# Column pieces of 512, 512 and 26 instead of 350, 350 and 350 in the projections of a decoder step

### Which function is being tuned?

```python
xn = _rmsnorm(x, p['norm1_g'])
z = jnp.einsum('btd,de->bte', xn, p['w_in'])
...
rg_x, rg_y, q, k, v, g_lr, g_out, m_a, m_b = jnp.split(z, split_points, axis=-1)
...
ya = jnp.einsum('btc,cd->btd', h * jax.nn.gelu(rg_y), p['w_branch_a'])
...
yb = jnp.einsum('btc,cd->btd', o.astype(x.dtype).reshape(B, T, V_DIM), p['w_branch_b'])
merged = jax.nn.sigmoid(m_a) * ya + jax.nn.sigmoid(m_b) * yb
x = x + jnp.einsum('btd,de->bte', merged, p['w_out'])
xn2 = _rmsnorm(x, p['norm2_g'])
u = jnp.einsum('btd,df->btf', xn2, p['w_ffn_up'])
uc, new_ffn_buf = _causal_dwconv(u, ffn_buf, p['ffn_conv_w'], p['ffn_conv_b'])
gate, val = jnp.split(uc, 2, axis=-1)
x = x + jnp.einsum('btf,fd->btd', jax.nn.gelu(gate) * val, p['w_ffn_down'])
```

### Which lines change?

The module-level tuple `SPANS` gives the pieces of columns: 0 to 512, 512 to 1024, 1024 to 1050. `tile_products` and `gate_product` go over these pieces instead of over three of `NW` = 350. The accumulator view `accv` becomes the first 1050 contiguous columns of the three banks, where it was the first 350 columns of each bank. What empties the accumulators reads and writes plain 1050-column rows, where both sides were viewed as 3 x 350; all such places change in the same way as the one in `evacuate` below. The loop of the last three units keeps its pieces of 350.

```diff
@@ -36,6 +36,7 @@
 NS = 10
 C = NT + NS
 NW = C // 3
+SPANS = ((0, 512), (512, 1024), (1024, C))
 H = 4
 DK = 128
 DV = 256
@@ -214,7 +210,7 @@
         acc = [ctx.enter_context(nc.psum_tensor(f"acc{s}", [P, 3, 512], F32)) for s in range(2)]
         sb6 = ctx.enter_context(nc.psum_tensor("small6", [P, 512], F32))
         sb7 = ctx.enter_context(nc.psum_tensor("small7", [P, 512], F32))
-        accv = [a[:, :, 0:NW] for a in acc]
+        accv = [a[:, :, :].rearrange("p a n -> p (a n)")[:, 0:C] for a in acc]
 
         def last_bank(m):
 
@@ -395,8 +391,8 @@
             def tile_products(s, t, g, xh, xl, first, last):
 
                 for w, x, a, z in ((whi, xh, first, False), (whi, xl, False, False), (wlo, xh, False, last)):
-                    for n in range(3):
-                        mm = nc.tensor.matmul(accv[g][:, n], w[s][:, t * P:(t + 1) * P], x[:, n * NW:(n + 1) * NW],
+                    for c0, c1 in SPANS:
+                        mm = nc.tensor.matmul(accv[g][:, c0:c1], w[s][:, t * P:(t + 1) * P], x[:, c0:c1],
                                               start=a, stop=z)
                 return mm
 
@@ -572,8 +568,8 @@
             def gate_product(g, n_grp, half):
 
                 pe.wait_ge(acc_free[g], n_grp)
-                for n in range(3):
-                    mm = nc.tensor.matmul(accv[g][:, n], gw[:, half * P:(half + 1) * P], xc[:, n * NW:(n + 1) * NW],
+                for c0, c1 in SPANS:
+                    mm = nc.tensor.matmul(accv[g][:, c0:c1], gw[:, half * P:(half + 1) * P], xc[:, c0:c1],
                                           start=True, stop=True)
                 mm.then_inc(gate_mm, 1)
 
@@ -1126,7 +1122,7 @@
             def evacuate(u, per, i, g, out, n_part=P):
 
                 dve.wait_ge(unit_done[slot_of(u)], nth(u, per, i) + 1)
-                nc.vector.tensor_tensor(view3(out), acc[g][0:n_part, :, 0:NW], view3(rms[0:n_part, :]), ALU.mult)\
+                nc.vector.tensor_tensor(out, accv[g][0:n_part], rms[0:n_part, :], ALU.mult)\
                     .then_inc(acc_free[g], 1)
 
 
```

More of the change, by code:

```diff
@@ L80 @@
 RP_N = 12 * KB
-def view3(t):
-    return t.rearrange("p (a n) -> p a n", a=3)
 def hd(t, n, w):
@@ L948, in rg_body @@
                 act.wait_ge(gate_mm, 2 * j + 1)
-                nc.scalar.activation(view3(rt), accv[1], ACT.Tanh, scale=0.5, bias=col(der, j)).then_inc(acc_free[1], 1)
+                nc.scalar.activation(rt, accv[1], ACT.Tanh, scale=0.5, bias=col(der, j)).then_inc(acc_free[1], 1)
                 plain()
@@ L956, in rg_body @@
                 act.wait_ge(h_step, 4 * j)
-                nc.scalar.activation(view3(it), accv[0], ACT.Tanh, scale=0.5, bias=col(der, j + KB)).then_inc(acc_free[0], 1)
+                nc.scalar.activation(it, accv[0], ACT.Tanh, scale=0.5, bias=col(der, j + KB)).then_inc(acc_free[0], 1)
                 act.preload_act_table_set(LN_EXP)
@@ L1396, in _ @@
                 dve.wait_ge(unit_done[0], nth(U_B + 1, 2, j) + 1)
-                nc.vector.scalar_tensor_tensor(view3(blk(MG, j)), view3(T[2]), 1.0, accv[0], ALU.add, ALU.mult)\
+                nc.vector.scalar_tensor_tensor(blk(MG, j), T[2], 1.0, accv[0], ALU.add, ALU.mult)\
                     .then_inc(acc_free[0], 1)
@@ L1414, in merge @@
                 dve.wait_ge(unit_done[0], nth(U_A + 1, 2, j) + 1)
-                nc.vector.scalar_tensor_tensor(view3(T[0]), view3(T[2]), 1.0, accv[0], ALU.add, ALU.mult)\
+                nc.vector.scalar_tensor_tensor(T[0], T[2], 1.0, accv[0], ALU.add, ALU.mult)\
                     .then_inc(acc_free[0], 1)
@@ L1432, in _ @@
                 dve.wait_ge(xr_loaded[k], 16)
-                nc.vector.tensor_tensor(view3(blk(X2, k)), accv[g], view3(blk(X2, k)), ALU.add).then_inc(acc_free[g], 1)
+                nc.vector.tensor_tensor(blk(X2, k), accv[g], blk(X2, k), ALU.add).then_inc(acc_free[g], 1)
                 dve.wait_ge(xh2_done, k + 1)
@@ L1468, in conv @@
                 dve.wait_ge(kept, F)
-                nc.vector.tensor_tensor(view3(e_t[:, 2:2 + C]), accv[g], view3(rms), ALU.mult).then_inc(acc_free[g], 1)
+                nc.vector.tensor_tensor(e_t[:, 2:2 + C], accv[g], rms, ALU.mult).then_inc(acc_free[g], 1)
                 dve.wait_ge(bias_sem, F + 1)
@@ L1501, in add @@
                 dve.wait_ge(acc_free[g], G_FFN[g] + grp + m // 2)
-                nc.vector.tensor_tensor(view3(blk(X2, m)), accv[g], view3(blk(X2, m)), ALU.add).then_inc(acc_free[g], 1)
+                nc.vector.tensor_tensor(blk(X2, m), accv[g], blk(X2, m), ALU.add).then_inc(acc_free[g], 1)
             GU, GD = GRP, KB // 2
```

### What did one profiled run look like?

The page is one execution under the profiler, slowest core; times in us unless marked ns, Lnnn a source line. Parts: engine busy times, 40 slices in busy tenths (PEclk is TensorE's granted clock), DMA queues, the critical chain, the costliest instruction groups (busy, mean ns, idle before and its releaser), DMA issues.

```text
span 1984.4 us, 29047 instructions
## 1 busy us (share of the span) xinstructions
PE 1932.3 (97%) x11890; PEld 1904.1 (96%) x11890; DVE 911.0 (46%) x918; ACT 422.9 (21%) x480; POOL 702.0 (35%) x324
## 2 busy tenths in 40 slices
PE   7999999999999999999999999999999999999997
PEld 6999888888889999999999999999999999999997
DVE  5211277877865311141234455536253535354546
ACT  4000154555532100020021221101010201010115
POOL 2333222322234333343443333334333333333353
PEclk9999999999999999999999999999999999999999
DMA  5221123222211111131122111111111111111112
GB/s 191 86 89 43 44 97 110 77 90 77 77 68 49 49 47 42 56 127 42 42 80 103 55 43 43 54 43 43 44 54 43 43 44 53 44 43 43 54 51 87
DMA packets 48167, 127.38 MB, mean 64 GB/s; under 512 B 6952, under 2 KB 19880, under 8 KB 48080
## 3 DMA queue, kind: packets, MB, share of 16 engines
q1 hardware_dynamic: 27744, 88.52, 13.5%
q10 hardware_dynamic: 20352, 37.78, 5.4%
HBM read 108.23 MB, written 18.31 MB: 64 GB/s over the span
## 4 chain that ended last, share of the span: by engine, by line
PE 92%; DVE 4%; issue 3%; ACT 1%; DMA 0%; DVEq 0%; SPq 0%
PE acc L399 84%; PE acc L576 1%; PE acc L737 1%; PE small L496 1%; PE small L499 1%; DVE rg_xc_h L1307 1%; PE small L508 1%; DVE rg_xc_h L1304 1%; PE small L471 0%; DVE rg_ext L1129 0%; PE small L737 0%; PE small L589 0%; DVE gla_bc_keT L1194 0%; DMA x_in<-in_x 0%; PE small L515 0%
## 5 line engine op out<-in xcount | busy, mean ns | idle before, releaser
L366 POOL TENSOR_TENSOR w_hi<-w_raw,ones 128x1024 fp32r<-128x1024 f32 x149 | 288.0, 1933 | 1232.2 <-PE acc L399 1220.5
L399 PE MATMUL acc<-xn_hi,w_hi 128*128 128x350 f32 x2520 | 558.9, 330 | 15.2 <-DVE xn_lo L1117 11.2
L399 PE MATMUL acc<-xn_lo,w_hi 128*128 128x350 f32 x2520 | 546.7, 325 | 0.0
L399 PE MATMUL acc<-xn_hi,w_lo 128*128 128x350 f32 x2520 | 544.1, 324 | 0.0
L399 PEld LDWEIGHTS acc<-xn_hi,w_hi 128*128 128x128 f32 x2520 | 430.4, 191 | 21.0 <-issue 13.1
L399 PEld LDWEIGHTS acc<-xn_lo,w_hi 128*128 128x128 f32 x2520 | 432.7, 190 | 0.0
L399 PEld LDWEIGHTS acc<-xn_hi,w_lo 128*128 128x128 f32 x2520 | 432.1, 190 | 0.0
L368 POOL TENSOR_TENSOR w_lo<-w_raw,w_hi 128x1024 fp32r<-128x1024 f32 x149 | 384.3, 2579 | 11.7
L1502 DVE TENSOR_TENSOR residual<-acc,residual 128x1050 f32<-128x1050 f32 x56 | 70.0, 1250 | 117.0 <-PE acc L399 117.0
L1473 DVE SCALAR_TENSOR_TENSOR tmp<-val_ext,ffn_params,tmp 128x1040 f32<-128x1040 f32 x48 | 98.1, 2044 | 39.8 <-ACT tmp L1049 37.0
L1473 DVE SCALAR_TENSOR_TENSOR gate_conv<-gate_ext,ffn_params,gate_conv 128x1040 f32<-128x1040 f32 x48 | 92.1, 1920 | 41.0 <-ACT gate_conv L1043 38.1
(11 more groups left out here) (218 smaller groups left out, 2089.4 us busy)
## 6 DMA issues: line engine op xcount, KB each, us to landing
w_raw<-in_w SPq DMA_DIRECT2D x153, 512.0 KB, 3.4
ha_scratch<-rg_gelu_ha ACTq DMA_DIRECT2D x8, 525.0 KB, 3.6
h<-ha_scratch ACTq DMA_DIRECT2D x8, 525.0 KB, 6.3
residual<-in_x ACTq DMA_DIRECT2D x8, 525.0 KB, 6.4
gla_qk_pair<-qk_scratch ACTq DMA_DIRECT2D x8, 512.0 KB, 5.8
smp_v_rows<-smp_v_scratch ACTq DMA_DIRECT2D x8, 512.0 KB, 6.5
out_gla_sample<-smp_state ACTq DMA_DIRECT2D x8, 512.0 KB, 3.8
smp_state<-in_gla_state ACTq DMA_DIRECT2D x7, 512.0 KB, 5.1
```

Source lines behind the costliest of these rows:

```text
L366: nc.gpsimd.tensor_tensor(whi[s], raw[s], one, ALU.mult).then_inc(w_hi_done[s], 1)
L399: mm = nc.tensor.matmul(accv[g][:, n], w[s][:, t * P:(t + 1) * P], x[:, n * NW:(n + 1) * NW], start=a, stop=z)
```

### How fast was the old version?

| | |
|---|---|
| time, median of 2 runs | 1989.71 us (1988.82 to 1990.61) |
| span of the profiled execution | 1984.4 us |
| TensorE matmul busy | 1932.3 us, 97% |
| TensorE weight load busy | 1904.1 us, 96% |
| VectorE (DVE) busy | 911.0 us, 46% |
| ScalarE (ACT) busy | 422.9 us, 21% |
| GpSimd (POOL) busy | 702.0 us, 35% |

### What was predicted before the run?

TensorE was taken to bound the kernel throughout; 3600 triples losing 68 ns (likeliest, 245 us), 25 ns (cheap, 90 us) or 111 ns (dear, 400 us) were weighed to some 225 us more, giving 2215 us, range 2070 to 2370.

### What happened to the run time?

Run time went up by 15.5%.

The changed kernel took 2297.63 us (median of 2 runs, 2297.23 to 2298.03) against 1989.71 us: 1.1551 times as long, 95% interval 1.153 to 1.1573, so 308 us more. The span of its profiled execution is 2295.4 us.

The account below looks back on a forecast made before the run.

Parts of the forecast that it names:

- TensorE is the bound: Whole kernel: TensorE is busy 97% of the span, so every column added or saved is paid or kept almost whole.
- A short piece costs a load of weights: Projections: the 26-column piece streams 11 ns and cannot hide the weight load of the piece behind it; likeliest 106 ns.
- The likeliest sum: Per triple (one product in its three pieces): 2 x 225 + 106 = 556 ns against 488, times 3600 is 245 us more.
- The 106: Cost in ns of the 26-column piece, read from sample products: sixteen f32 matmuls, one column wide, take 1.70 us.
- The cheap case: Per triple: the short piece costs one pass's load, 2 x 230 + 53 = 513 ns, 25 ns more, 90 us in all.
- the likeliest case: All 3600 triples at 556 ns instead of 488, 68 ns more each: 245 us more.
- The emptying of the accumulators changes nothing: Eviction of the accumulators: reading from contiguous columns changes nothing on the path.
- The way to no loss: Per triple: 17 ns per piece vanish behind 512 columns, short piece costs 53 ns; 483 ns, time stays about 1985 us.

### Why was the prediction right, and which terms were off?

The main cause, shown: TensorE loads 128x128 weights before every matmul and does so while the matmul before it streams. A piece of 26 columns streams 11 ns and then leaves the engine to wait for the load of the next piece. Such a piece occupies TensorE for about 118 ns instead of the 28 of its columns and the fixed extra, 3600 times. That makes 324 us, of which 23 us vanished in the attention stage; the measured loss is 308 us.

- **TensorE is the bound, and added time is paid almost whole.** Right: the projections' matmuls were 84% of the chain of waits and are 90% now, and 308 of 328 us came through.
- **A short piece costs a load of weights.** Right, and the mechanism is shown from four sides. With the short piece left out of all but the first product of each accumulator the kernel took 1951.5 us. With 128 columns in it instead of 26 it took 2292.7 us, no more than the changed kernel's 2297.6, so the load and not the columns sets its length. With 66 of 128 weight columns in the piece behind it the time fell by 149 us, to 2149.1; with 66 in the short piece itself it stayed (2302.6 us, single runs, where 5 us are noise). The exposed load is that of the piece that follows. Why the piece takes 112 (mean over most of the kernel) to 118 ns (timeline) and not just the 109 estimated for a load stays open.
- **The likeliest sum, 556 ns for a triple, was 22 ns short.** 578 ns were measured. Two terms were mis-sized: the pieces of 512 are 230 ns each, not 225, since the 17 ns that a piece of 350 pays are fixed and paid here too (10 ns for the pair), and the short piece is 118 ns, not the 106 read from products one column wide (12 ns). Together 79 us. The 106 had been carried over from f32 products to fp32r products, for which no row stood; that it came within 12 ns only the runs could tell.
- **The cheap case, one load for 53 ns, was wrong, and so was weighing it in.** It came from the guess that an f32 matmul of 106 ns contains two loads. A load in fp32r is about 109 ns: cutting 62 columns off it took 53 ns off its record. Weighing it with the others drew the forecast from 2235 down to 2215 us, away from the measured 2297.6.
- **Absorption was left out.** Between the score products of the attention stage, where TensorE had waited 21 us for VectorE and waits 2.5 us now, 23 us of the loss vanished: 19 us are waits, and the granted clock, which had fallen to 0.50 for some us behind such waits, was 0.97 over the stretch instead of 0.95. It worked against the two terms above: 245 us predicted for the likeliest case, + 79, - 23, is 301 us. The triple before was 487 ns and not 488 (4 us), the gate products add 1 us, and 2 us stay open to the measured 308.
- **The emptying of the accumulators changes nothing.** Right: with only the pieces back at 350 columns and the new contiguous emptying kept, the ratio to the kernel before was 1.0005 (0.9992 to 1.0018).
- **The way to no loss** asked that the 17 ns vanish behind 512 columns and that the short piece cost 53 ns. Neither holds: 17 ns are there in pieces of 350 (163 against 146) and of 512 (230 against 213), and the short piece cost 118. The sum was also not carried through: 483 against 488 ns, 3600 times, are 18 us less and give 1972 us, not about 1985.

The Trainium skill, page "TensorE: Matmul & The Clock Gate", section "LDWEIGHTS (loading the stationary operand)", gives a load as its number of weight columns over 1.2, in ns: 107 for 128 columns, 52 for the 62 left out. The runs agree: the record of a load with 62 columns fewer was 53 ns shorter, from which 128 columns are estimated at 109 ns. The Trainium skill says on the same page, section "Back-to-back issue gap", that the distance of matmuls in a stream is set by both operations; that also agrees, since narrowing only the load behind the short piece took 149 us off. The figure that this section of the Trainium skill gives for such a stream, some 131 ns for 512 columns, does not agree: 230 ns were measured here for fp32r, and the measurement decides.

### What carries over to other kernels?

When every matmul reloads its weights, price a piece as the longer of its columns (plus the fixed extra that the trace shows) and the load of the weights behind it, and cut the free dimension so that no piece falls below the load: here 1050 columns as three of 350 cost 487 ns, as 512 + 512 + 26 578 ns, with the same number of instructions. Filling banks to the brim isn't a gain in itself; the remainder pays. To see it in a trace look at the distances between the starts of weight loads, and at the record of the matmul behind a short one, not at busy shares: TensorE went from 97% to 99% busy as it got slower.

### What was unexpected of the hardware?

- A matmul in fp32r took 17 ns more than its columns at 2.4 GHz, at 350 columns (163 ns) as at 512 (230 ns), while f32 products with as many columns show next to nothing of it (two of 512 in 0.86 us before, 430 ns each, 215 for each of two passes if there are two). Where the 17 ns come from no run here tells; narrowing the hidden load of the short piece did not shorten the time.
- The record of a matmul can begin before its weights are there: behind a short piece 0.48 us for 512 columns, elsewhere 0.39. The wait is inside the busy time, not in an idle gap.
- Widening a piece from 26 to 128 columns cost nothing (2292.7 us against 2297.6) and to 256 only 20 us, 6 ns a piece for 230 columns.
- Leaving the short piece out shortened the attention stage by only 4 us: shorter products made TensorE wait longer (22.9 us against 2.5), and after waits of some 3 us the granted clock was 0.50 for several us (422 to 424 us of that run), 0.93 over the stretch instead of 0.97.
